# Narrow expert jobs: rows added one unit earlier, the last chunk's product ahead of the last weight units

## The diff under test

On VectorE the scattered rows are added after the split of unit 5 in a narrow job (before: unit 6), and TensorE scatters after unit 2 (before: unit 3). For the last of the seven chunks the product stands ahead of the split of unit 40 (before: behind it), its low part ahead of the split of unit 41 (before: behind it); on ScalarE the SiLU, the product's high part and the copies of the rows gathered for the next job stand ahead of the split of unit 41. VectorE's low part of the gathered rows stays behind the last split. No instruction is added or dropped.

```diff
--- before.py
+++ after.py
@@ -566,7 +566,20 @@
             def narrow_pass(n0, s0, pair, job):
 
                 done = pair * FF_CHUNKS
+
+                def silu_turned(c):
+                    act.wait_ge(pair_turned, done + (c + 1))
+                    nc.scalar.activation(narrow_silu, ps[:, 6, 0:BANK // 2], ACT.Silu).then_inc(silu_t_ready, 1)
+
+                def pair_high(c):
+                    act.wait_ge(pair_ready, done + (c + 1))
+                    nc.scalar.activation(narrow_activations(c)[:, 0, :, :], narrow_act.rearrange("p (f n) -> p f n", f=4), ACT.Copy).then_inc(pair_hi_ready, 1)
+
                 for i in range(len(FFN)):
+                    if i == len(FFN) - 1:
+                        silu_turned(FF_CHUNKS - 1)
+                        pair_high(FF_CHUNKS - 1)
+                        gathered_high(job + 1, narrow_next=False)
                     split_hi(n0 + i, s0 + i, job=job)
                     if i == 2:
                         y_high(job)
@@ -579,14 +592,10 @@
                         if LAST_UP[c] == i - 2:
                             act.wait_ge(unit_used, n0 + (LAST_UP[c] + 1))
                             nc.scalar.activation(narrow_up, ps[:, 1, :], ACT.Copy).then_inc(up_copied, 1)
-                        if NARROW_TURN_AFTER[c] == i - 3:
-                            act.wait_ge(pair_turned, done + (c + 1))
-                            nc.scalar.activation(narrow_silu, ps[:, 6, 0:BANK // 2], ACT.Silu).then_inc(silu_t_ready, 1)
-                        if NARROW_TURN_AFTER[c] == i - 4:
-                            act.wait_ge(pair_ready, done + (c + 1))
-                            nc.scalar.activation(narrow_activations(c)[:, 0, :, :], narrow_act.rearrange("p (f n) -> p f n", f=4), ACT.Copy).then_inc(pair_hi_ready, 1)
-                            if c == FF_CHUNKS - 1:
-                                gathered_high(job + 1, narrow_next=False)
+                        if NARROW_TURN_AFTER[c] == i - 3 and c < FF_CHUNKS - 1:
+                            silu_turned(c)
+                        if NARROW_TURN_AFTER[c] == i - 4 and c < FF_CHUNKS - 1:
+                            pair_high(c)
 
             def y_high(job):
 
@@ -892,28 +901,38 @@
             def narrow_pass(n0, s0, pair, job):
 
                 done = pair * FF_CHUNKS
+
+                def multiply_turned(c):
+                    dve.wait_ge(silu_t_ready, done + (c + 1))
+                    if c:
+                        dve.wait_ge(pair_lo_ready, done + c)
+                    v.tensor_tensor(narrow_act, narrow_silu, ps[:, 6, BANK // 2:BANK], ALU.mult).then_inc(pair_ready, 1)
+
+                def pair_low(c):
+                    hi, lo = (narrow_activations(c)[:, s, :, :] for s in range(2))
+                    dve.wait_ge(pair_hi_ready, done + (c + 1))
+                    v.tensor_tensor(lo, narrow_act.rearrange("p (f n) -> p f n", f=4), hi, ALU.subtract).then_inc(pair_lo_ready, 1)
+
                 for i in range(len(FFN)):
+                    if i == len(FFN) - 2:
+                        multiply_turned(FF_CHUNKS - 1)
+                    if i == len(FFN) - 1:
+                        pair_low(FF_CHUNKS - 1)
                     split_lo(n0 + i, s0 + i, job=job)
                     if i == 2:
                         y_low(job)
-                    if i == 6:
+                    if i == 5:
                         add_scattered(job)
                     if i == 9:
                         turn_slots(job)
                     if i == 12:
                         make_slots(job + 1, narrow_next=False)
                     for c in range(FF_CHUNKS):
-                        if NARROW_TURN_AFTER[c] == i - 3:
-                            dve.wait_ge(silu_t_ready, done + (c + 1))
-                            if c:
-                                dve.wait_ge(pair_lo_ready, done + c)
-                            v.tensor_tensor(narrow_act, narrow_silu, ps[:, 6, BANK // 2:BANK], ALU.mult).then_inc(pair_ready, 1)
-                        if NARROW_TURN_AFTER[c] == i - 4:
-                            hi, lo = (narrow_activations(c)[:, s, :, :] for s in range(2))
-                            dve.wait_ge(pair_hi_ready, done + (c + 1))
-                            v.tensor_tensor(lo, narrow_act.rearrange("p (f n) -> p f n", f=4), hi, ALU.subtract).then_inc(pair_lo_ready, 1)
-                            if c == FF_CHUNKS - 1:
-                                gathered_low(job + 1, narrow_next=False)
+                        if NARROW_TURN_AFTER[c] == i - 3 and c < FF_CHUNKS - 1:
+                            multiply_turned(c)
+                        if NARROW_TURN_AFTER[c] == i - 4 and c < FF_CHUNKS - 1:
+                            pair_low(c)
+                gathered_low(job + 1, narrow_next=False)
 
             def gathered_low(job, narrow_next):
                 for b in range(2):
@@ -1449,7 +1468,7 @@
                     if h == 0 and kind == "down":
                         pe.wait_ge(pair_lo_ready, done + (c + 1))
                     multiply(i).then_inc(unit_used, 1)
-                    if i == 3:
+                    if i == 2:
                         scatter(job)
                     if i == 7:
                         turn_slots(job)
```

## The computation

```python
def swiglu(h, w_gate, w_up, w_down):
    return (jax.nn.silu(h @ w_gate) * (h @ w_up)) @ w_down

def moe_swiglu(h, router, we_gate, we_up, we_down):
    logits = (h @ router).astype(F32)
    top_val, top_idx = lax.top_k(logits, TOP_K_EXPERTS)
    gates = jax.nn.softmax(top_val, axis=-1)
    dense_gate = jnp.sum(jax.nn.one_hot(top_idx, N_EXPERTS, dtype=F32) * gates[..., None], axis=-2)
    out = jnp.zeros_like(h)
    for e in range(N_EXPERTS):
        out = out + dense_gate[..., e:e + 1].astype(h.dtype) * swiglu(h, we_gate[e], we_up[e], we_down[e])
    return out
```

## Baseline

| | before |
|---|---|
| time, median of 3 runs (lowest to highest) | 1490.71 us (1490.42 to 1494.94) |
| profiled execution: its time, its span | 1492.45 us, 1490.2 us |
| busy share TensorE, VectorE, ScalarE | 93%, 77%, 64% |
| weight loads, best of the 40 slices | 389 GB/s |
| mean over the span | 295 GB/s |
| split of a unit, mean: ScalarE L459, VectorE L677 | 1894 ns, 2266 ns |
| additions of scattered rows (L935): first, last start | 657.9 us, 1376.6 us, seven in all |

### Its profile

How to read it: one execution, slowest core, us unless ns; L and a number is a source line. 1 busy time by engine, 2 the same in 40 slices (tenths; PEclk the granted TensorE clock), 3 DMA queues, 4 the chain that set the end, 5 groups by cost and what they waited for, 6 DMA issues and landing times.

```text
span 1490.2 us, 18249 instructions
## 1 busy us (share of the span) xinstructions
PE 1382.8 (93%) x6851; PEld 1134.5 (76%) x6851; DVE 1146.2 (77%) x889; ACT 949.3 (64%) x768; POOL 25.9 (2%) x30
## 2 busy tenths in 40 slices
PE   6999999999999699989899998989998898999896
PEld 5887888888888578867678877768887677887674
DVE  4666554444556798889989898889888898989887
ACT  4454434333544467777877777877777886777775
POOL 0001000000000200000000000000000000000000
PEclk9999999999999799999999999999999999999999
DMA  9643655555543779999999999999999999999991
GB/s 364 215 135 127 216 180 197 178 190 173 175 168 113 261 266 334 372 377 373 363 389 384 331 378 361 362 388 379 339 368 373 358 382 389 358 339 378 368 364 45
DMA packets 186678, 440.08 MB, mean 295 GB/s; under 512 B 7136, under 2 KB 21472, under 8 KB 186336
## 3 DMA queue, kind: packets, MB, share of 16 engines
q1 hardware_dynamic: 185584, 435.75, 81.0%
q0 software_dynamic: 720, 2.62, 0.5%
q10 hardware_dynamic: 288, 0.52, 0.1%
HBM read 437.82 MB, written 1.05 MB: 294 GB/s over the span
## 4 chain that ended last, share of the span: by engine, by line
PE 75%; DVE 11%; issue 6%; ACT 6%; DMA 0%; POOL 0%; POOLq 0%; DVEq 0%; ACTq 0%
PE ps_all L1137 19%; PE ps_all L1139 19%; PE ps_all L1138 19%; DVE w_lo L677 8%; ACT w_hi L459 5%; PE ps_all L1433 5%; PE ps_all L1438 4%; PE ps_all L1420 3%; PE ps_all L1345 1%; PE ps_all L1472 1%; DVE rows_sb L688 1%; DMA gain<-in_l_mix_norm 0%; DVE act_even L914 0%; PE ps_all L1233 0%; PE ps_all L1232 0%
## 5 line engine op out<-in xcount | busy, mean ns | idle before, releaser
L677 DVE TENSOR_TENSOR w_lo<-raw,w_hi 128x2048 fp32r<-128x2048 f32 (+1 forms) x270 | 607.3, 2266 | 211.4 <-ACT w_hi L459 211.0
L459 ACT ACTIVATE w_hi<-raw 128x2048 fp32r<-128x2048 f32 (+1 forms) x270 | 509.0, 1894 | 220.0 <-PE ps_all L1139 192.7
L1137 PE MATMUL ps_all<-w_lo,h_hi 128*128 128x512 f32 (+2 forms) x960 | 374.8, 390 | 17.9 <-DVE w_lo L677 11.7
L1139 PE MATMUL ps_all<-w_hi,h_hi 128*128 128x512 f32 (+2 forms) x960 | 370.7, 386 | 0.0
L1138 PE MATMUL ps_all<-w_hi,h_lo 128*128 128x512 f32 (+2 forms) x960 | 370.3, 386 | 0.0
L677 DVE TENSOR_TENSOR w_lo<-masks,w_hi 128x2048 fp32r<-128x2048 f32 x96 | 218.5, 2290 | 35.4 <-ACT w_hi L459 35.3
L1137 PEld LDWEIGHTS ps_all<-w_lo,h_hi 128*128 128x128 f32 x960 | 181.0, 189 | 57.1 <-DVE w_lo L677 7.8
L459 ACT ACTIVATE w_hi<-masks 128x2048 fp32r<-128x2048 f32 x96 | 183.5, 1915 | 52.5 <-PE ps_all L1139 33.0
L1139 PEld LDWEIGHTS ps_all<-w_hi,h_hi 128*128 128x128 f32 x960 | 180.9, 188 | 33.7
L1138 PEld LDWEIGHTS ps_all<-w_hi,h_lo 128*128 128x128 f32 x960 | 181.2, 189 | 32.5
L1438 PE MATMUL ps_all<-w_lo,h_hi 128*128 128x512 f32 x448 | 183.7, 410 | 18.5 <-DVE w_lo L677 18.5
(11 more groups left out here) (222 smaller groups left out, 1203.2 us busy)
## 6 DMA issues: line engine op xcount, KB each, us to landing
raw<-in_l_we_gate SPq DMA_DIRECT2D x80, 1024.0 KB, 7.3
raw<-in_l_we_up SPq DMA_DIRECT2D x64, 1024.0 KB, 7.0
raw<-in_l_we_down SPq DMA_DIRECT2D x48, 1024.0 KB, 7.0
masks<-in_l_we_down SPq DMA_DIRECT2D x48, 1024.0 KB, 7.1
masks<-in_l_we_up SPq DMA_DIRECT2D x40, 1024.0 KB, 7.8
raw<-in_l_w_in SPq DMA_DIRECT2D x24, 912.0 KB, 4.9
late<-in_l_we_gate SPq DMA_DIRECT2D x16, 1024.0 KB, 7.2
late<-in_l_we_down SPq DMA_DIRECT2D x16, 1024.0 KB, 7.4
```

What stands on the lines that cost most here:

```text
L459: nc.scalar.activation(slot(w_hi, s % SPLIT_SLOTS, cols), place[:, 0:cols], ACT.Copy).then_inc(hi_ready, 1)
L677: v.tensor_tensor(slot(w_lo, s % SPLIT_SLOTS, cols), raw_place(s, job)[0][:, 0:cols], slot(w_hi, s % SPLIT_SLOTS, cols), ALU.subtract).the ...
L1137: mm(dst, a_hi, b_lo, start=start, stop=False)
L1139: return mm(dst, a_hi, b_hi, start=False, stop=stop)
```

## Expected

ScalarE, VectorE and TensorE were taken to run as one chain behind the queue of weight loads. Starts 12 us and ends 5 us make 17: 1490.7 - 17 = 1473.7, say 1474 us, 8 times in 10 between 1468 and 1481.

## Timing with the edit

Faster: a run takes 0.81% less time than it did.

The kernel after the change took 1481.00 us (median of 4 runs, 1480.07 to 1481.15) beside 1491.59 us of the kernel before: 10.6 us less, ratio 0.9919 with a 95% interval of 0.9905 to 0.9932. It lies inside the range of 1468 to 1481 us, at its far edge, and 7 us above the 1474 us that were forecast. The profiled execution took 1481.15 us, its span is 1478.9 us (before 1490.2 us).

The account below looks back on a forecast made before the run.

Parts of the forecast that it names:

- The starts of the narrow jobs: Start of each narrow job: earlier addition and scatter close almost all VectorE idle time, about 3.0 us a job, 12 in four.
- The end of the narrow job that is followed by no jump, and the end of the last one: Ends of narrow jobs on entering the loop and at the last job: about 1.5 us and 2.1 us won.
- The two returns of the loop: Narrow jobs' ends at the loop's jump: ScalarE stands 3.76 us, its last instruction ends 0.8 us sooner, gain 2 x 0.8.
- The weight loads: Queue of weight loads ahead of the engines: 389 GB/s in its best slice, a pair of jobs needs about 367.

## Looking back

### Why the prediction held, and which step of it failed

The change made the kernel 10.6 us faster (1491.59 to 1481.00 us), and the main cause is the earlier addition of the scattered rows near the start of each narrow job. TensorE must not write the first turned pair of a narrow job before VectorE has added the rows that lie in the same bank, ScalarE's next gate copy waits for that turn, and its splits of the weights stand behind the copy; so VectorE stood idle 2.4 to 3.9 us a job, and 0.2 us after the change. With only the addition and the scatter one unit (1 MB of weights) earlier, the four narrow jobs took 415.0 us in place of 428.1 and the kernel 1483.1 us beside 1492.0. With only the other half of the change, the last chunk's product ahead of the last two units, it took 1492.0 us beside 1492.0, a ratio of 1.0005.

- **The starts of the narrow jobs** were forecast at 3.0 us a job, 12 us in four. They gave 2.6, 4.3, 3.0 and 3.3 us, 13.2 in all. The mechanism was right; that the size came out is in part luck. In the profiled execution of the kernel before, TensorE's clock had fallen at the last three of these starts (granted 0.71 from 900 to 910 us, 0.79 from 1138 to 1146 us, 0.83 from 1376 to 1386 us), and the row of 3.1 us on which the forecast rests is the last of them; in the kernel after the clock stood at 1.00 at all four. Where it was 1.00 before, at the first start and at all four of the kernel before as straight code, VectorE's idle time was 2.4 us. So the wait itself gave about 2.6 us a job, the gain of the first one, and the rest came with the low clock, which stood behind such a wait at some starts and not at others.
- **The end of the narrow job that is followed by no jump, and the end of the last one**, were forecast at 1.5 and 2.1 us. Both gave 1.9. At the first of them most of this was the clock again: it took 20.9 us before (granted clock 0.66 from 754 to 759 us) and 19.0 after, but in the kernel before as straight code 19.5 at two such ends, where the clock was 1.00, and 20.9 at the third, where it was 0.72.
- **The two returns of the loop** are the step that failed. The forecast took ScalarE for the engine that sets them: it stands 3.8 us at its jump, its last instruction ends only 0.8 us sooner, so the return gains 0.8 us. They lost instead: from 22.6 and 22.5 us to 23.9 and 24.5, 3.3 us lost where 1.6 were to be gained. TensorE jumps too. Before, its products of the narrow job's last two units (40 and 41) waited for the low part of the last product, ran late and in part at half clock, and ended 1.4 us before the next job's first, a wait that VectorE's split ended; its jump did not show. After, they end early, and TensorE stands 4.5 us with nothing to wait for that the profile shows: its first product starts 1.3 us after VectorE's split is ready. ScalarE's part of the forecast came out, and better: that split was ready 1.3 us sooner behind the narrow job's end than before. Then the clock falls, and at the first return eight of the next products start 0.43 us apart in place of 0.23 us, 1.6 us more, in a wide job, whose speed TensorE sets. Together 2.9 us there, where the return without them would have gained 1.7; at the second return the two cost 3.6 us, as more products ran at half clock. With straight code on TensorE alone the idle time ended with VectorE's split, the clock stayed up, the returns took 20.9 us, and the kernel 1475.3 us; with straight code on ScalarE alone the kernel took 1480.3 us, and TensorE still stood 4.6 us at the first return.
- **The weight loads** were taken to have room, and they had: with the loop written out on all engines the same loads were done in 1469.8 us.
- **Ahead of the first narrow job** the profiled execution lost 2.3 us, in code that the change doesn't touch, and the forecast had no term for it. Two stretches at half clock hold 2.0 us of it: 0.6 us from 136 to 142 us (granted 0.72, before 1.00) and 1.4 us from 544 to 548 us (0.60, before 1.00). Near 544 us the clock fell in all seven other kernels of this study, also in the kernel before as straight code, and not in the profiled execution of the kernel before, so this is no cost of the change. Why the clock fell in the one and not in the other stays open.

Against the forecast of 17 us, the starts brought 1.2 us more, the two ends without a jump 0.2 us more, the returns 4.9 us less, and the stretch ahead of the first narrow job 2.3 us less: by spans 11.3 us in all. The total is right to its sign and within its range, at the edge; the returns are not.

On the jump, the Trainium skill, page "Runtime: NRT & Kernel Launch", section "Instruction fetch mechanics", says that a taken branch breaks the sequential prefetch of instructions, and that the engine then stalls until the page at the target has been fetched, where that page isn't in the window of two pages that the engine holds. This case's trace agrees as to a stop, with 4.5 us on TensorE at each return of the changed kernel and 3.3 to 3.8 us on ScalarE at each return of both kernels, and with no such stop in straight code; that the engine fetches instructions in it no row shows. On the clock, the Trainium skill, page "TensorE: Matmul & The Clock Gate", section "What's actually happening", says that the gate passes all or half of the pulses by how busy the array has been. This case's trace agrees as to the two levels, with starts 0.43 us apart behind 4.5 us of idle time (granted clock 0.57 over 4 us) and 0.23 us apart later (1.00).

Why the jump took so little visible time before is argued, not shown: from the end of VectorE's instruction that sets free the last products to the next job's first product it was 7.1 and 7.0 us before and 6.7 us after, nearly the same, as if TensorE's sequencer had gone on to the jump while the released products still ran. Before, VectorE's split ended that time, so it only bounds the jump from above.

### What to carry to other kernels

A wait that is removed just ahead of a loop's return is worth only what the slowest jump leaves of it; ask of every engine when it reaches its jump, not only of the one whose idle time shows one now. Work that must be late is best placed where another engine's stop hides it: here the kernel before spent TensorE's low clock on the last two units of a narrow job, while ScalarE stood at its jump, and the kernel after spends it in the wide job. Where two moves are made together, run each alone: here the first alone gave 8.9 us beside 10.6 for both, and the second alone none. And look at the granted clock before an idle time is taken for the size of a gain: here it added up to 1.5 us to a wait of 2.4.

### What the runs showed that was not expected

A jump that the trace before did not show on TensorE stood there with 4.5 us once nothing hid it. How long TensorE stood did not alone tell what its clock did. All six idle times of 4.5 us ahead of a wide job, two each in the change, in its later half alone and in the change with straight code on ScalarE, were followed by 1.2 GHz; two of 3.2 us at the same place, with TensorE in straight code, were not. Of the waits of 2.9 us ahead of unit 40, both at the returns of the kernel before were (starts 0.43 us apart), but in the same kernel as straight code two of four were not; and one wait of 2.3 us near 542 us was followed by it in seven of eight profiled executions. In straight code the kernel before took 5.7 us less and the kernel after 11.2 us less (1486.36 beside 1492.02, 1469.82 beside 1481.00). By the traces not all of this is the two returns: 2.2 us of the kernel before were won at the starts of the narrow jobs, where the clock did not fall this time.
